# Transposing the normalised rows for FFN 1 by DMA transposes from SBUF to SBUF

### Which function is being tuned?

```python
merged = sigmoid(g_a + b_a) * (y_a @ w_a_proj) + sigmoid(g_b + b_b) * (y_b @ w_b_proj)
x = x + rms_norm(merged @ w_out, norm_mix_post)     # (2048, 1024)
h = rms_norm(x, norm_ffn_pre)
f = square(relu(h @ w_ff1)) @ w_ff2                 # 1024 -> 4096 -> 1024
x = x + rms_norm(f, norm_ffn_post)
```

### What was edited?

The transposes leave TensorE's and ACT's order lists. SyncE issues one `dma_start_transpose` for each row, from `xn3` into `h2T`, placed among its loads and stores. Whoever waited for the copies, or for the transposes to free `xn3`, waits on the semaphores `d_ht` of the two buffers.

```diff
+GPE = [t for t in GPE if t[0] != "t"]
+OACT = [t for t in OACT if t[0] != "c"]
...
+def xn3_of(i):
+    return 0 if i < 4 else i % 2
...
+def turned(b, n):
+    return 16 * len([i for i in range(n) if xn3_of(i) == b])
...
     # tensor: FFN 1
             if j < 2:
-                s.wait_ge(s_oc, 8 * h + 4)
+                for b in range(2):
+                    s.wait_ge(d_ht[b], turned(b, 8 * h + 4))
...
-        def out_transpose(i):
-            s.wait_ge(s_on, i + 1)
...
-            transposes(tbank(i), xn3[0 if i < NEARLY else i % 2]).then_inc(s_ot, 1)
...
     # scalar
-            s.wait_ge(s_ot, i + 1)
-            e.activation(out=h2T[:, :, 128 * i:128 * i + 128], in_=ps(tbank(i)).bitcast(BF16).rearrange("p (k t) -> p k t", k=8),
-                         func=AF.Copy).then_inc(s_oc, 1)
...
     # vector: token sums
-            s.wait_ge(s_oc, 8 * h + 8)
+            for b in range(2):
+                s.wait_ge(d_ht[b], turned(b, 8 * h + 8))
...
     # vector: the normalised row
-                b = 0 if i < NEARLY else i % 2
-                before = [k for k in range(i) if (0 if k < NEARLY else k % 2) == b]
-                if before:
-                    s.wait_ge(s_ot, before[-1] + 1)
+                b = xn3_of(i)
+                s.wait_ge(d_ht[b], turned(b, i))
                 stt(xn3[b][:], x_[:], u[:, 7:8], gpre[:], ALU.mult, ALU.mult).then_inc(s_on, 1)
...
     # sync
+        def turn(i):
+            b = xn3_of(i)
+            s.wait_ge(s_on, i + 1)
+            e.dma_start_transpose(out=h2T[:, :, 128 * i:128 * i + 128], in_=xn3[b][:]).then_inc(d_ht[b], 16)
...
         for i in range(4, 16):
             if i == 15:
                 load_w1(0, 8)
             store_x1(i)
+            turn(i - 1)
             if i < 11:
                 load_xo(i + 5)
...
+        turn(15)
```

More of the change, by code:

```diff
@@ L112 @@
 NMIX = 5
-GPE += "f0.0 f0.1 o11:0 t8 o11:1 o11:2 o11:3 f0.2 f0.3 f0.4 t9 f0.5 f0.6".split()
-OACT += "1.0 c8 s11 2.0 3.0 c9 4.0 1.1 q10 2.1 c10 q11 3.1 s12 4.1 c11".split()
+GPE = [t for t in GPE if t[0] != "t"]
+OACT = [t for t in OACT if t[0] != "c"]
+GPE += "f0.0 f0.1 o11:0 o11:1 o11:2 o11:3 f0.2 f0.3 f0.4 f0.5 f0.6".split()
+OACT += "1.0 s11 2.0 3.0 4.0 1.1 q10 2.1 q11 3.1 s12 4.1".split()
 for _k in range(1, NMIX):
-    GPE += ("f%d.0 f%d.1 o%d:0 o%d:1 f%d.2 f%d.3" % (_k, _k, 11 + _k, 11 + _k, _k, _k)).split() + (["t10"] if _k == 1 else [])
+    GPE += ("f%d.0 f%d.1 o%d:0 o%d:1 f%d.2 f%d.3" % (_k, _k, 11 + _k, 11 + _k, _k, _k)).split()
     GPE += ("o%d:2 f%d.4 o%d:3" % (11 + _k, _k, 11 + _k)).split()
-    GPE += (["t%d" % (10 + _k)] if _k > 1 else []) + ["f%d.5" % _k, "f%d.6" % _k] + (["t11"] if _k == 1 else [])
+    GPE += ["f%d.5" % _k, "f%d.6" % _k]
     if _k > 1:
-        OACT += ["1.%d" % _k, "q%d" % (10 + _k), "2.%d" % _k, "3.%d" % _k, "s%d" % (11 + _k), "4.%d" % _k, "c%d" % (10 + _k)]
+        OACT += ["1.%d" % _k, "q%d" % (10 + _k), "2.%d" % _k, "3.%d" % _k, "s%d" % (11 + _k), "4.%d" % _k]
     if _k > 1:
@@ L131, in obank @@
     return ((4, 5), (6, 7))[i % 2]
-def tbank(i):
-    return 3 if i <= 1 else 2 + i % 2
+def xn3_of(i):
+    return 0 if i < 4 else i % 2
+def turned(b, n):
+    return 16 * len([i for i in range(n) if xn3_of(i) == b])
 def rounds(g0):
@@ L356, in build_nc @@
     s_m3, s_m2, s_mg, s_cb = [sem("s_" + n) for n in ("m3", "m2", "mg", "cb")]
-    s_o, s_os, s_or, s_op, s_oa, s_oq, s_o2, s_on, s_ot, s_oc = [
-        sem("s_" + n) for n in ("o", "os", "or", "op", "oa", "oq", "o2", "on", "ot", "oc")]
+    s_o, s_os, s_or, s_op, s_oa, s_oq, s_o2, s_on = [sem("s_" + n) for n in ("o", "os", "or", "op", "oa", "oq", "o2", "on")]
+    d_ht = sems("d_ht", 2)
     s_f = sems("s_f", 7)
@@ L680, in out_proj @@
                 m.then_inc(s_o, 1)
-        def out_transpose(i):
-            s.wait_ge(s_on, i + 1)
-            before = [k for k in range(i) if tbank(k) == tbank(i)]
-            if before:
[L686 to L691, removed]
-            transposes(tbank(i), xn3[0 if i < NEARLY else i % 2]).then_inc(s_ot, 1)
         for t in GPE:
@@ L700, in tensor @@
                     out_proj(i, q)
-            elif t[0] == "t":
-                out_transpose(int(t[1:]))
             else:
@@ L752, in tensor @@
                 ba, bb = pairs[(g - g0) % 4]
-                if h == 0 and q == 12:
-                    out_transpose(15)
                 if j < 2:
@@ L765, in tensor @@
                         else:
-                            s.wait_ge(s_oc, 16)
+                            s.wait_ge(s_mg, 32)
                     else:
@@ L935, in scalar @@
                     out_act(s, e, square, "q", 15)
-                if h == 0 and q == 13:
-                    out_act(s, e, square, "c", 15)
                 if j in (0, 2, 4, 5):
@@ L968, in out_act @@
             square(junk6[0 if early else 1][:], xo[xslot[i]][:], u[:, 5:6]).then_inc(s_oq, 1)
-        else:
-            s.wait_ge(s_ot, i + 1)
-            e.activation(out=h2T[:, :, 128 * i:128 * i + 128], in_=ps(tbank(i)).bitcast(BF16).rearrange("p (k t) -> p k t", k=8),
-                         func=AF.Copy).then_inc(s_oc, 1)
     def vector(e):
@@ L1209, in ffn1 @@
                 if n == 8:
-                    s.wait_ge(s_ot, 16)
+                    for b in range(2):
+                        s.wait_ge(d_ht[b], turned(b, 16))
                     s.wait_ge(s_oq, 16)
@@ L1789, in sync @@
                 store_x1(1)
+                turn(0)
                 load_xo(3)
@@ L1797, in sync @@
                 store_x1(2)
+                turn(1)
                 load_xo(7)
@@ L1800, in sync @@
                 store_x1(3)
+                turn(2)
         for i in range(4, 16):
```

### Where does the old version spend its time?

The page is one execution under the profiler, slowest core; times in us unless marked ns, Lnnn a source line. Parts: engine busy times, 40 slices in busy tenths (PEclk is TensorE's granted clock), DMA queues, the critical chain, the costliest instruction groups (busy, mean ns, idle before and its releaser), DMA issues.

```text
span 1143.5 us, 21808 instructions; the slowest of 8 cores (1137.1 to 1143.5 us)
## 1 busy us (share of the span) xinstructions
PE 1099.7 (96%) x7348; PEld 558.4 (49%) x7348; DVE 731.8 (64%) x1224; ACT 485.8 (42%) x746; POOL 140.9 (12%) x253
## 2 busy tenths in 40 slices
PE   7899999999899999999999999899999999999996
PEld 3656656665455445444444444344444444444442
DVE  6767778777776459554454478867757165774525
ACT  4546667666786752122111237554321223341131
POOL 3300000000003330000000016310000050000002
PEclk9999999999999999999999999999999999999999
DMA  8685678687732459999897759945574478447433
GB/s 233 180 168 126 133 150 156 102 153 150 131 55 63 71 81 138 216 213 205 207 230 184 209 182 315 282 155 171 201 258 163 143 251 250 146 169 258 150 114 141
DMA packets 95342, 197.36 MB, mean 173 GB/s; under 512 B 39169, under 2 KB 55681, under 8 KB 90370
## 3 DMA queue, kind: packets, MB, share of 16 engines
q1 hardware_dynamic: 86082, 154.02, 43.9%
q0 software_dynamic: 9152, 41.95, 23.7%
HBM read 193.84 MB, written 56.62 MB: 219 GB/s over the span
## 4 chain that ended last, share of the span: by engine, by line
PE 82%; ACT 4%; issue 4%; DVE 4%; DMA 3%; POOL 1%; SPq 0%; DVEq 0%; ACTq 0%; POOLq 0%
PE pst L385 82%; DMA sb_xt<-x 2%; ACT sb_Lr L806 2%; DVE sb_ybT L979 1%; ACT sb_Et L800 1%; DMA sb_r<-w_bf 1%; PE pst L400 1%; ACT sb_Lr L810 1%; ACT sb_junk L781 1%; DVE sb_xn L982 1%; DMA out<-sb_hx 1%; DVE sb_QT L1004 0%; DVE sb_tp L982 0%; POOL sb_st L1421 0%; POOL sb_st L1419 0%
## 5 line engine op out<-in xcount | busy, mean ns | idle before, releaser
L800 ACT ACTIVATE sb_Et<-pst 128x1024 bf16<-128x1024 f32 (+3 forms) x160 | 133.8, 884 | 74.6 <-PE pst L385 71.5
L875 ACT ACTIVATE sb_sn<-pst 128x512 f32<-128x512 f32 x105 | 62.4, 597 | 185.5 <-PE pst L385 185.2
L385 PE MATMUL pst<-sb_r,sb_hid 128*128 128x512 bf16 x640 | 139.1, 379 | 0.0
L385 PE MATMUL pst<-sb_hT,sb_wqk 128*128 128x512 bf16 x512 | 122.3, 383 | 7.1 <-DVE sb_hT L1027 4.2
L385 PE MATMUL pst<-sb_merged,sb_r 128*128 128x512 bf16 x512 | 122.5, 379 | 3.9 <-DMA sb_r<-w_bf 2.1
L385 PE MATMUL pst<-sb_hT,sb_wg 128*128 128x512 bf16 x512 | 115.9, 379 | 0.0
L871 ACT ACTIVATE sb_sg<-pst,sb_small 128x512 f32<-128x512 f32 x64 | 43.8, 687 | 164.4 <-PE pst L385 164.4
L979 DVE TENSOR_TENSOR sb_PT<-sb_Et,sb_EB 128x1024 bf16<-128x1024 bf16 (+6 forms) x200 | 94.4, 511 | 23.7 <-ACT sb_Et L800 22.2
L385 PEld LDWEIGHTS pst<-sb_r,sb_hid 128*128 128x128 bf16 x640 | 62.6, 98 | 75.6
L385 PE MATMUL pst<-sb_TB,sb_r 128*128 128x512 bf16 x384 | 95.3, 384 | 1.0 <-ACT sb_sne L875 0.7
L385 PEld LDWEIGHTS pst<-sb_merged,sb_r 128*128 128x128 bf16 x512 | 49.4, 98 | 66.0 <-issue 9.5
(11 more groups left out here) (119 smaller groups left out, 1591.3 us busy)
## 6 DMA issues: line engine op xcount, KB each, us to landing
w_bf<-w POOLq DMA_DIRECT2D x32, 512.0 KB, 7.5
sb_PB<-w_bf SPq DMA_DIRECT2D x32, 512.0 KB, 9.3
w_comb<-sb_PB SPq DMA_DIRECT2D x32, 512.0 KB, 8.2
sb_r<-w_comb SPq DMA_DIRECT2D x32, 512.0 KB, 5.9
sb_r<-w_comb SPq DMA_DIRECT2D x16, 1024.0 KB, 5.4
sb_r<-w_bf SPq DMA_DIRECT2D x32, 384.0 KB, 5.0
sb_r<-w_bf SPq DMA_DIRECT2D x12, 1024.0 KB, 5.3
sb_xt<-x SPq DMA_DIRECT2D x16, 512.0 KB, 12.4
```

Of the source, the lines that this page charges most:

```text
L385: return e.matmul(out, lhsT=l, rhs=r, start=start, stop=stop, skip_group_check=True)
L800: e.activation(out=Et[n % 3][:, :, 0:W], in_=psall[:, 2 * (n % 2):2 * (n % 2) + 2, 0:W], func=AF.Exp, scale=0.125).then_inc(s_ex, 1)
L875: e.activation(out=dst[:], in_=ps(bk), func=AF.Copy).then_inc(sig, 1)
```

### How fast was the old version?

| what | value |
|---|---|
| three runs | 1143.81, 1145.31, 1145.39 us; median 1145.31 us |
| span of the profiled execution, slowest core | 1143.5 us (cores: 1137.1 to 1143.5 us) |
| TensorE matmul busy | 1099.7 us, 96% of the span |
| VectorE busy | 731.8 us, 64% |
| ACT busy | 485.8 us, 42% |
| HBM read and written | 193.84 MB and 56.62 MB |

### What did the forecast say?

The prediction took TensorE to bound the kernel where the change acts. From 1145.3 us it took 8.5 us for transpose blocks leaving TensorE and added 3 us for waits and later sums, giving 1140 us, between 1133 and 1168 us.

### What happened to the run time?

Run time went up by 1.1%.

The kernel became slower: 1156.9 us (median of four runs, 1156.0 to 1163.3) where the kernel before took 1144.9 us (median of four); the ratio is 1.011 (95% interval 1.0096 to 1.0128), 12 us at the medians. The profiled execution took 1163.33 us, the longest of the four, and its slowest core (core 5) spans 1161.8 us; the cores lie between 1146.4 and 1161.8 us.

A forecast was written before the change was run, and what follows sets the result against it.

The forecast's parts named there:

- The sum of the prediction: Whole kernel: 1145.3 - 8.5 + 3 = 1140 us, with 0.45 for faster by over 0.2%.
- TensorE bounds the stretch at full clock: From 676 to 790 us TensorE's busy times add to 107.6 of 114 us at the full granted clock.
- sixteen blocks of 0.45 to 0.61 us: Blocks of eight transposes leaving TensorE's queue save 7.3 to 9.8 us in all, nearly all on the path.
- The landing estimate of 5 to 10 us: Each 256 KB DMA transpose on SyncE's queue, estimated from plain 384 and 512 KB transfers landing 5.7 to 8.7 us after issue.
- the forecast's second choice: Slower by over 0.2%, chance 0.42, if DMA transposes are much dearer than plain transfers or hold SyncE's queue; about 1165 us.
- 10 us of SyncE's queue for each transpose: Slower case: sixteen take 160 us where the stretch has 105; weights and rows come late, FFN 1 hides only part.
- the mean distance of the sixteen blocks, 7 us: Blocks run from 677.4 to 782.1 us, 7 us apart on average, setting the time each landing has.
- two buffers are enough from the fifth row on: With two buffers alternating, a landing has about 14 us less 1.3 us of the normalising operation, which is enough.
- out-projections queued ahead on TensorE hide most of it: First four rows, one buffer: VectorE may wait up to 4 us for each of three rows, mostly hidden by TensorE's queued work.
- the prediction charged 3 us: One charge for VectorE's waits at the first four rows' single buffer and for later landings delaying the token sums a little.
- the prediction's 8.5 us of blocks: Gain subtracted in the sum for the transpose blocks leaving TensorE's queue, put at 7.3 to 9.8 us.

### Why was the prediction wrong?

**The main cause.** FFN 1 cannot start its sums before the first eight rows are transposed, and through SyncE's queue and DMA engines that were 93 to 96% busy there before the change, row 7 arrives over 20 us later than it did through TensorE (landed at 740.1 us, copied by 715.8 before). In the two profiles the sums, which VectorE computes, start at 740.2 us in place of 717.3. TensorE, which bounded this stretch, stood 14.2 us for rows that VectorE could not scale while it waited for buffers, and 9.8 us for the sums. With eight buffers instead of two VectorE no longer waited for a buffer, but for 19.8 us before the sums, and the kernel took 1159.6 us; with 2.3 MB of weights and gains also moved from ahead of row 7's transpose to behind it, that wait fell to 10.5 us and the time to 1149.9 us. With only the last eight rows by DMA there was no loss: 1144.2 us. The copy of row 7 in the timeline before the change:

```profile
714.75 1.02 ACT L971 ACTIVATE sb_merged<-pst 128x1024 bf16<-128x1024 bf16 x1
```

**Where row 7 lost its time.** In the changed kernel row 7 was normalised by 726.5 us, 13.5 us later than before, as VectorE had waited for buffers; it was issued at 730.7 and landed at 740.1. With eight buffers most of the time went by before the issue: over the eight cores 12.6 to 19.7 us passed from the end of the row's normalising to the issue, and 7.3 to 8.7 us from the issue to the sums. With the 2.3 MB out of the way it was 2.4 to 7.2 and 7.6 to 8.7 us; with transposes of half the size 5.8 to 9.8 and 9.7 to 10.8 us. Both runs gave back time in SyncE's queue, and none behind the issue. The sum of the prediction has no term for the time in the queue: it counts a landing from the issue on.

**What was right, and in part.** TensorE bounds the stretch at full clock before the change, and sixteen blocks of 0.45 to 0.61 us leave its queue (7.2 to 9.8 us; the lower end was given as 7.3). The landing estimate of 5 to 10 us held the median of 8.7 us of the nine transposes up to 740 us, though not the longest of 13.1. A slower kernel was the forecast's second choice at 0.42, for about 1165 us, by way of 10 us of SyncE's queue for each transpose and of weights and rows that come late behind it. The queue was held, but for 1.5 us at the median and 7.9 us at most, and fourteen transposes that nobody needs, with holds of up to 7.2 us, delayed nothing that cost time (1145.0 us): what came late were the transposes themselves. That 1156.9 us lies between 1133 and 1168 us says little, as this range was drawn around both outcomes.

**Where it failed: the average spacing.** The prediction forecast a gain of 5 us. It took the mean distance of the sixteen blocks, 7 us, as the time that each landing has, or 14 us with two buffers in turn. The sixteen blocks are not evenly spread. The timeline of VectorE before the change has the dense part (rows 3 to 8, then the first sum):

```profile
695.37 1.28 DVE L982 SCALAR_TENSOR_TENSOR sb_xn<-sb_xo,sb_st,sb_gpre 128x1024 bf16<-128x1024 f32 x1
699.16 1.28 DVE L982 SCALAR_TENSOR_TENSOR sb_xn<-sb_xo,sb_st,sb_gpre 128x1024 bf16<-128x1024 f32 x1
703.55 1.28 DVE L982 SCALAR_TENSOR_TENSOR sb_xn<-sb_xo,sb_st,sb_gpre 128x1024 bf16<-128x1024 f32 x1
707.94 1.28 DVE L982 SCALAR_TENSOR_TENSOR sb_xn<-sb_xo,sb_st,sb_gpre 128x1024 bf16<-128x1024 f32 x1
711.72 1.28 DVE L982 SCALAR_TENSOR_TENSOR sb_xn<-sb_xo,sb_st,sb_gpre 128x1024 bf16<-128x1024 f32 x1
716.11 1.28 DVE L982 SCALAR_TENSOR_TENSOR sb_xn<-sb_xo,sb_st,sb_gpre 128x1024 bf16<-128x1024 f32 x1
717.31 1.22 DVE L979 TENSOR_TENSOR sb_TB<-sb_merged 128x2048 bf16<-128x2048 bf16 x1
```

Rows come 4.1 us apart there, from 695.37 to 716.11 us. One buffer leaves 2.9 us for a landing, two leave about 7, and the first sum starts 4.3 us after row 7 is normalised (713.0 to 717.3 us), with transpose, copy and row 8 in between. The timeline after the change shows what landings of 4 to 13 us make of that (rows 2, 3 and 8, then the first sum):

```profile
699.38 1.28 DVE L968 SCALAR_TENSOR_TENSOR sb_xn<-sb_xo,sb_st,sb_gpre 128x1024 bf16<-128x1024 f32 x1 [8.21 <-DMA sb_merged<-sb_xn]
704.88 1.28 DVE L968 SCALAR_TENSOR_TENSOR sb_xn<-sb_xo,sb_st,sb_gpre 128x1024 bf16<-128x1024 f32 x1 [1.62 <-DMA sb_merged<-sb_xn]
...
734.28 1.28 DVE L968 SCALAR_TENSOR_TENSOR sb_xn<-sb_xo,sb_st,sb_gpre 128x1024 bf16<-128x1024 f32 x1 [5.17 <-DMA sb_merged<-sb_xn]
740.22 1.22 DVE L965 TENSOR_TENSOR sb_TB<-sb_merged 128x2048 bf16<-128x2048 bf16 x1 [4.65 <-DMA sb_merged<-sb_xn]
```

Row 2 waited 8.2 us because one landing took 13.1. That two buffers are enough from the fifth row on fell with the spacing (5.2 us before row 8). The claim that out-projections queued ahead on TensorE hide most of it fell too: VectorE's next scaling stands behind its wait, and TensorE waited 14.2 us for these scalings.

**The mis-sized term.** For waiting at the buffers and at the sums together the prediction charged 3 us. On the slowest core TensorE's waits for the two measure 14.2 + 9.8 = 24.0 us. To this comes the clock, for which it had no term: busy time times what is missing of the granted clock, over the four stretches from 676 to 760 us (0.96, 0.87, 0.81, 0.85), gives 0.8 + 2.0 + 1.4 + 2.2 = 6.4 us, an estimate. Gone are the prediction's 8.5 us of blocks and the 3.6 us that TensorE had waited for normalised rows ahead of them. The sum is 24.0 + 6.4 - 8.5 - 3.6 = 18.3 us; the slowest cores of the two profiles differ by 1161.8 - 1143.5 = 18.3 us. On core 6 the same sum is 16.0 + 4.0 - 12.1 = 7.9 us, and its span grew by 6.8. The profiled run was the longest of four, and the medians differ by 12.0 us.

**Load alone was harmless.** With fourteen transposes of the same size added to the old kernel for nobody the time stayed at 1145.0 us, with the DMA engines just as full. With rows 0 to 7 left on TensorE and only rows 8 to 15 by DMA it was 1144.2 us, no loss and no gain.

**The price of a transpose.** Measured in a queue of their own (with ACT issuing them, in an execution of 1198.5 us), transposes moved 151 GB/s by the time of their packets, and plain transfers beside them 308. The Trainium skill, page Advanced Engine Details and Errata, section X-Bar Transpose (TRN2), says that transpose DMAs are as fast as regular ones; these numbers differ by a factor of two, and the measurement decides. The 3.1 us of the quickest landing on the slowest core stand against 0.45 to 0.61 us for a row's eight blocks on TensorE. The Trainium skill, page VectorE: DVE Perf Modes, section The three transpose paths, has the same order for one 128x128 block, 390 ns by TensorE and 1309 ns by DMA; the trace agrees with the order and shows a wider gap for a whole row. With ACT's copy counted the gap of the quickest landing nearly closes: before the change row 7 was in place 2.8 us after it was normalised (713.0 to 715.8 us).

**Still open.** That row 7 waits in SyncE's queue is shown, but not why the queue moves slowly. No run separates the order within it from the load on the engines: moving 2.3 MB back relieves both, and so does halving the transposes; with the issues on ACT's queue they were held up by ACT's own order. The program also puts each row's transpose behind the store of the next row, and this order was not varied. Part of the wait (6.5 to 10.5 us) was left even with the 2.3 MB out of the way; what it would take to remove it was not tried.

### What carries over to other kernels?

Moving work from the bounding engine to the DMA engines trades its busy time for a landing, and the landing is paid wherever somebody stands in order behind it; look for the first consumer that needs several landings at once, here the sums over eight rows. Compare the landing with the spacing of the rows in the densest part and not with the average over the stage, and look at what is queued ahead of its issue at that moment, as a landing counted from the issue leaves that out. A load that nobody waits for may cost nothing on engines that look full, so a test with unneeded transfers tells load from latency.

### What did the runs show of the hardware?

The issue of a DMA transpose held SyncE's queue for 1.2 us at least and up to 7.9 us over the eight cores, and 9.1 us with eight buffers, where a plain issue in the same stretch mostly took 0.3 to 1 us; transfers behind it wait that long to be issued. A row of 256 KB was moved in 1,056 packets of under 512 bytes: these rose from 39,169 to 56,065 in the whole kernel, by 16 times 1,056. TensorE's granted clock fell from 1.00 to 0.81 in a stretch of 20 us in which TensorE was busy for 7.5, so it ran at the lower of its two levels (1.2 and 2.4 GHz) for part of it; from 760 us on, with TensorE busy throughout, it stood at 1.00 again.
